# A hybrid attention and MLP block on eight cores: FF1 in tiles of 512 tokens, another staging of W_ff1, early activation-table loads, and a new instruction order

## The chip, the cores and the metric

The kernel runs on all 8 cores of one Trainium2 chip. Each core takes one batch element (8192 tokens of width 1024), and the cores exchange nothing. The metric is the device time of the slowest core in microseconds. TensorE (PE) multiplies; VectorE (DVE), ScalarE (ACT) and GpSimd (POOL) do the elementwise work; SyncE (SP), ACT and POOL also issue DMAs.

## The reference, cut to what matters

```python
proj = einsum('bsd,de->bse', x, w_in)                 # 1792 columns: q 512 | k 128 | v 128 | u 512 | v_g 512
attn = banded_window_attention(q, k, v, sink)         # |t-s| <= 128, ALiBi, 8 query heads on 2 kv heads, sink logit
sgu  = gelu(u) * (W_s @ LN(gelu(v_g)) + b)            # per chunk of 128 positions, 8 channel groups
mix  = concat(RMSNorm(attn), RMSNorm(sgu)) @ w_out
x1   = LN1(ALPHA * x + mix)
out  = LN2(ALPHA * x1 + relu(x1 @ w_ff1)**2 @ w_ff2)  # D_FF = 4096
```

## The kernel before

**Stages.** A block is 128 tokens; there are 64 of them on a core. For each block, `front` makes the products with w_in (q at L681, k and v at L687 and L689, u and v_g at L695 and L697), `sgu` the spatial gating (the spatial product at L713), `attention` the scores (L738), their bias (DVE, L744), exponentials (ACT, L747) and the product with v (L751), and `mix` transposes the two halves on PE (L776), copies them out (DVE, L779), multiplies by w_out (L782) and does LN1. x1 goes to DRAM twice, in f32 (x1s) and in bf16 (x1h). FF1 reads x1h back through a transposing DMA (L806), 256 tokens at a time: for each tile i, 32 chunks of 128 hidden columns, each 8 matmuls of 256 columns (L829), two chunks side by side in one PSUM bank; ACT takes the relu out of the bank (L833), and DVE (L835) or ACT (L838) squares it; h goes to DRAM (hsc) in one DMA of 256 KB for four chunks (L839). When all fronts and all of FF1 are done, FF2 (L867) runs over 32 tiles of 256 tokens with w_ff2 in SBUF: 64 matmuls of 512 columns for each 128 tokens, then LN2 and the store.

**Order.** The program is recorded first. Each operation gets a priority `v` (a block number plus an offset such as `V_FF`, and for FF1 a lag in blocks) and a modelled duration. `Rec.schedule` is a list scheduler: it runs the record on modelled engines and DMA queues (`_d_pe`, `_d_dve`, `_d_act`, `_d_pool`, `HOP`, `TBL`, `DMA_FIX`, `DMA_RATE`) and writes down the order in which each engine took its operations. That order is emitted, with semaphore waits for the dependencies. On the chip each engine keeps to its order, so an instruction that waits holds up everything behind it on its engine.

**W_ff1.** It is loaded once, at the start, in 32 pieces of 512 KB on SP's queue (`load_w1`, L587), through three f32 staging buffers that lie over the three x1T buffers of FF1. DVE casts two pieces of three to bf16 (L592) and POOL the third (L590). w_out goes through the same buffers and a fourth (L661), cast by DVE (L663).

**Tables.** Exp and Gelu lie in different activation tables. A table is loaded (an ACT_TABLE_LOAD) in front of the first activation that needs it, so the load stands behind whatever that activation waits for: 63 loads at L700 (Gelu) and 63 at L747 (Exp).

**PSUM and residual.** FF1 uses two banks in turn. In FF2 the residual and result of 256 tokens is one buffer (x1r), so DVE's L874 for the second 128 tokens waits until POOL is done with the first 128 (L889).

The lines that decide these things, from the functions printed below:

```python
rd, wr = ([sg], [w1p[k], w1q[q]]) if r == 0 else ([sg, w1q[q]], [w1p[k]])     # L588, sg = w1st[k % 3]
R.at(2 * i + lag(i) + V_FF, 2.0, 72)                                          # L813, priority of FF1 tile i
for c in range(8)], [w1q[g]] + w1p[4 * g:4 * g + 4] + x1T[i % NX1],           # L831, FF1 waits for a quarter of W_ff1's column groups
```

## Time and profile before

| | |
|---|---|
| three runs, us | 2736.93, 2870.37, 3171.15 (median 2870.37) |
| profiled execution, us | 2747.33 |
| its span on the slowest core (core 2), us | 2745.7 |
| spans of cores 0 to 3 | 2741.4 to 2745.7, granted TensorE clock 0.973 to 0.977 |
| spans of cores 4 to 7 | 2726.5 to 2729.5, granted TensorE clock 0.985 |
| busy, share of the span | PE 96%, DVE 51%, ACT 40%, POOL 24% |

The span runs from the first to the last instruction of a core; 1.6 us lie around it. Busy time of PE counts modelled ends of pipelined matmuls, so time per matmul is read here from starts, or from counts in a stretch, not from the mean of one. The granted clock is TensorE's, as a share of full speed. An engine's idle time has the releaser beside it, the work whose end let it go on.

### The profile page before, as it was taken

To read this page: it belongs to the slowest core of one execution; us is meant where nothing else is said; L and a number is where in the kernel's file an instruction comes from. 1 tells how busy PE (TensorE), PEld (TensorE's weight loads), DVE (VectorE), ACT (ScalarE), POOL (GpSimd) and SP (SyncE) were. 2 spreads that over 40 slices of the span, in tenths; PEclk is the share of its full clock that TensorE was granted. 3 is DMA by queue.
4 is the path that set the end of the run, shared out by engine and by line. 5 is a ranking of instruction groups with operands and counts; after the bars stand their busy time and mean duration, and the time that the engine had idled before them with its cause. 6 is when DMAs were issued, how large, how long until landed. Compare 5 with 4: busy or idle time off the path is not lost.

```text
span 2745.7 us, 55945 instructions; the slowest of 8 cores (2726.5 to 2745.7 us)
## 1 busy us (share of the span) xinstructions
PE 2628.2 (96%) x20122; PEld 1684.9 (61%) x20332; DVE 1391.5 (51%) x2562; ACT 1091.1 (40%) x1853; POOL 662.8 (24%) x941
## 2 busy tenths in 40 slices
PE   4679999999999999999999999999999999999998
PEld 2347776776777677677777777864444444444443
DVE  5776667677667767767667673112122221122213
ACT  3345555655656565565656654520001100011000
POOL 1331212212112211211111111113234332344323
PEclk8789999999999999999999999999999999999987
DMA  8764434433433443343443336873445334354332
GB/s 257 223 158 120 110 103 112 117 97 109 124 109 101 112 117 105 105 120 103 116 116 96 116 102 150 180 192 123 141 166 177 130 129 163 138 184 146 132 107 77
DMA packets 181474, 362.53 MB, mean 132 GB/s; under 512 B 79696, under 2 KB 79696, under 8 KB 172112
## 3 DMA queue, kind: packets, MB, share of 16 engines
q1 hardware_dynamic: 141488, 224.97, 25.1%
q10 hardware_dynamic: 16528, 91.76, 9.9%
q0 software_dynamic: 23184, 42.22, 9.5%
q8 instruction: 164, 2.69, 0.4%
q14 instruction: 110, 0.90, 0.1%
HBM read 216.54 MB, written 150.99 MB: 134 GB/s over the span
## 4 chain that ended last, share of the span: by engine, by line
PE 90%; issue 2%; DVE 2%; DMA 2%; ACT 2%; POOL 1%; SPq 0%; DVEq 0%; POOLq 0%; ACTq 0%
PE psum L867 32%; PE psum L829 30%; PE psum L782 8%; PE psum L681 4%; PE psum L695 4%; PE psum L697 4%; PE psum L738 2%; PE psum L751 2%; PE psum L906 1%; DMA arena<-w_gu 1%; PE psum L776 1%; PE psum L687 1%; PE psum L689 1%; DMA arena<-w_ff 1%; PE psum L713 1%
## 5 line engine op out<-in xcount | busy, mean ns | idle before, releaser
L829 PE MATMUL psum<-arena 128*128 128x256 bf16 x8192 | 983.6, 273 | 4.1 <-ACT arena L833 1.5
L867 PE MATMUL psum<-arena 128*128 128x512 bf16 x3888 | 878.1, 384 | 5.7 <-DVE arena L874 0.9
L829 PEld LDWEIGHTS psum<-arena 128*128 128x128 bf16 x8192 | 771.3, 98 | 141.7 <-issue 42.4
L867 PEld LDWEIGHTS psum<-arena 128*128 128x128 bf16 x3968 | 390.0, 99 | 493.0 <-issue 58.1
L833 ACT ACTIVATE arena<-psum 128x512 f32<-128x512 f32 x512 | 302.9, 593 | 296.5 <-PE psum L829 287.7
L669 POOL TENSOR_SCALAR arena<-arena 128x1 f32<-128x1 f32 x320 | 78.1, 244 | 1405.2 <-DVE arena L880 462.5
L884 ACT ACTIVATE arena<-arena 128x1024 f32<-128x1024 f32 x62 | 77.0, 1241 | 814.3 <-DVE arena L882 441.4
L874 DVE SCALAR_TENSOR_TENSOR arena<-psum,arena 128x512 f32<-128x512 f32 x124 | 85.8, 692 | 614.3 <-PE psum L867 544.0
L747 ACT ACTIVATE arena<-arena 128x512 bf16<-128x512 f32 x380 | 231.6, 626 | 202.0 <-DVE arena L744 166.3
L744 DVE SCALAR_TENSOR_TENSOR arena<-psum,arena 128x512 f32<-128x512 f32 x380 | 249.1, 678 | 7.8 <-PE psum L738 7.1
L782 PE MATMUL psum<-arena 128*128 128x512 bf16 x960 | 226.5, 388 | 14.1 <-DVE arena L779 6.8
L835 DVE TENSOR_TENSOR arena<-arena 128x512 bf16<-128x512 f32 x256 | 175.4, 685 | 120.2 <-ACT arena L833 111.1
L670 POOL TENSOR_TENSOR arena<-arena 128x1 f32<-128x1 f32 x320 | 220.4, 689 | 44.1 <-POOL arena L669 2.2
L681 PE MATMUL psum<-arena 128*128 128x128 bf16 x2048 | 162.6, 222 | 20.9 <-ACT arena L616 16.9
L782 PEld LDWEIGHTS psum<-arena 128*128 128x128 bf16 x1024 | 100.5, 99 | 126.4 <-issue 24.2
L838 ACT ACTIVATE arena<-arena 128x512 bf16<-128x512 f32 x256 | 159.9, 625 | 22.3 <-ACT arena L833 1.3
L887 POOL TENSOR_TENSOR arena<-arena 128x1024 f32<-128x1024 f32 x62 | 131.6, 2122 | 117.6 <-ACT arena L884 117.6
L681 PEld LDWEIGHTS psum<-arena 128*128 128x128 bf16 x2048 | 132.1, 99 | 37.3 <-issue 32.4
L889 POOL TENSOR_TENSOR arena<-arena 128x1024 f32<-128x1024 f32 x62 | 131.5, 2122 | 4.7
L697 PE MATMUL psum<-arena 128*128 128x512 bf16 x496 | 120.0, 383 | 10.2 <-DVE arena L614 7.8
L785 DVE SCALAR_TENSOR_TENSOR arena<-psum,arena 128x512 f32<-128x512 f32 x128 | 88.5, 692 | 65.4 <-PE psum L782 63.8
L695 PE MATMUL psum<-arena 128*128 128x512 bf16 x464 | 113.0, 383 | 6.7 <-DVE arena L614 2.8
(84 smaller groups left out, 2030.0 us busy)
## 6 DMA issues: line engine op xcount, KB each, us to landing
hsc<-arena SPq DMA_DIRECT2D x256, 256.0 KB, 2.3
arena<-hsc ACTq DMA_DIRECT2D x58, 1024.0 KB, 5.2
arena<-x SPq DMA_DIRECT2D x64, 512.0 KB, 4.8
x1s<-arena SPq DMA_DIRECT2D x64, 512.0 KB, 2.7
out<-arena SPq DMA_DIRECT2D x31, 1024.0 KB, 4.8
arena<-x1s ACTq DMA_DIRECT2D x29, 1024.0 KB, 5.4
arena<-xt POOLq DMA_DIRECT2D x64, 256.0 KB, 5.0
arena<-w_ff SPq DMA_DIRECT2D x32, 512.0 KB, 5.5
```

What stands on the lines that cost most here:

```text
L670: R.pool(lambda e: e.tensor_tensor(out=outb.ap, in0=outb.ap, in1=mhalf.ap, op=ALU.pow), [outb, mhalf], [outb], 50)
L681: R.pe(lambda e, ic=ic, pq=pq: [e.matmul(pq.ap[:, ic * 128:(ic + 1) * 128], lhsT=w_in_q.ap[:, c, ic * 128:(ic + 1) * 128], rhs=xt.ap[:, c, :],
L695: R.pe(lambda e: [e.matmul(pgu.ap, lhsT=xt.ap[:, c, :], rhs=w_in_gu.ap[:, c, :], start=(c == 0), stop=(c == 7)) for c in range(8)], [xt, w ...
L697: R.pe(lambda e: [e.matmul(pgv.ap, lhsT=xt.ap[:, c, :], rhs=w_in_gv.ap[:, c, :], start=(c == 0), stop=(c == 7)) for c in range(8)], [xt, w ...
L744: R.dve(lambda e, j=j, h=h, sSb=sSb: e.scalar_tensor_tensor(out=sSb.ap, in0=psS[h].ap, scalar=0.125, in1=biasT.ap[:, j, h * 512:(h + 1) * ...
L747: R.act(lambda e, sSb=sSb, ptb=ptb: e.activation(out=ptb.ap, in_=sSb.ap, func=AF.Exp), [sSb], [ptb], 512, "el")
L782: R.pe(lambda e, hf=hf, pp=pp: [e.matmul(pp.ap, lhsT=mixT.ap[:, c, :], rhs=w_out_bf[c].ap[:, hf * 512:(hf + 1) * 512], start=(c == 0), sto ...
L829: R.pe(lambda e, fc=fc, ph=ph, z=z: [e.matmul(ph.ap[:, z * 256:(z + 1) * 256], lhsT=w1q[fc // 4].ap[:, c, (fc % 4) * 128:(fc % 4 + 1) * 12 ...
L833: R.act(lambda e, ph=ph, r_=r_: e.activation(out=r_.ap, in_=ph.ap, func=AF.Relu), [ph], [r_], 512)
L835: R.dve(lambda e, hk=h2[k], r_=r_: e.tensor_tensor(out=hk.ap, in0=r_.ap, in1=r_.ap, op=ALU.mult), [r_] + hg, [h2[k]], 512)
L838: R.act(lambda e, hk=h2[k], r_=r_: e.activation(out=hk.ap, in_=r_.ap, func=AF.Square), [r_] + hg, [h2[k]], 480)
L867: R.pe(lambda e, s_=s_, q=q: [e.matmul(ps[s_][hf].ap, lhsT=hb[fc // 16].ap[:, fc % 16, s_ * 128:(s_ + 1) * 128], rhs=w2c[fc // 4].ap[:, fc ...
```

## The change

FF1 is done in 16 tiles of 512 tokens in place of 32 of 256. A chunk of 128 hidden columns is now 8 matmuls of 512 columns that fill a PSUM bank alone, so a matmul has twice the columns and there are 4096 in place of 8192 (and as many weight loads). x1T has two buffers of 512 tokens. h of two chunks and 512 tokens goes to DRAM in two DMAs, one for each 256 tokens, with runs of 512 B in SBUF where the one DMA before had runs of 2 KB. ACT does all squares of tile 0; from tile 1 on DVE does every other one, as before.

W_ff1 goes through six staging buffers: two over the second x1T buffer, four over the space of w1q[6] and w1q[7], which are filled last. ACT casts 16 pieces, DVE 8, POOL 8. Four of the eight w_out casts go to ACT, and ACT copies q out of PSUM for blocks 0 to 6.

Where the planner switches ACT's table, it now puts a one-element activation of the new table into ACT's order at the time when ACT comes free, so that the load stands in front of the wait.

The planner's durations, and the priorities and lags of FF1, are other numbers. In FF2 the residual is tracked in halves of 128 tokens.

```diff
-HOP = 80.0
+HOP = 140.0
 TBL = 1283.0
+TINY = 190.0
-    return sum((c / 2.4 + 2.5) if c >= 128 else 31.0 for c in cols)
+    return sum((c / 2.4 + (4.0 if c > 256 else 5.5)) if c >= 128 else 31.0 for c in cols)
-    return 230.0 + 0.833 * n
+    return 180.0 + 0.85 * n
...
-            if e == "act" and o.tbl is not None:
+            if e == "act" and o.tbl is not None and o.tbl != tblstate[0]:
+
+                w = Op()
+                w.eng, w.fn, w.is_dma, w.signal, w.ticket, w.sem, w.semval = "act", self.warm[o.tbl], False, False, None, None, None
...
+                w.fin = efree[e] + TBL + TINY
+                streams[e].append(w)
                 tblstate[0] = o.tbl
...
-    LAG0, LAG1, GROW = 2, 6, 2
+    HX0 = 8
+    LAG0, LAG1, STEP = 0, 4, 3
...
-    NX1 = 3
+    NX1 = 2
...
-        ap = A.alloc(BF16, [8, 256])
+        ap = A.alloc(BF16, [8, 512])
...
+    s67 = [[Buf(w1q[q].ap.rearrange("p c n -> p (c n)")[:, h * 2048:(h + 1) * 2048].bitcast(F32), f"st{q}{h}") for h in range(2)] for q in (6, 7)]
+    slots = w1st + s67[1] + s67[0]
...
+    def cast(k, rd, wr, out, src):
+        if k % 4 == 1:
+            R.dve(lambda e: e.tensor_copy(out=out, in_=src), rd, wr, 1024, 2)
+        elif k % 4 == 3:
+            R.pool(lambda e: e.tensor_copy(out=out, in_=src), rd, wr, 512)
+        else:
+            R.act(lambda e: e.activation(out=out, in_=src, func=AF.Copy), rd, wr, 1024)
...
-        sg = w1st[k % NX1]
+        j = (k + 4) % 6 if k < 24 else (k % 4 if k < 28 else k % 2)
+        sg = slots[j]
...
-        R.dve(lambda e: e.tensor_copy(out=dst.ap, in_=pq.ap), [pq], [dst, gate[b]], 512)
+        if b < 7:
+            R.act(lambda e: e.activation(out=dst.ap, in_=pq.ap, func=AF.Copy), [pq], [dst, gate[b]], 512)
+        else:
+            R.dve(lambda e: e.tensor_copy(out=dst.ap, in_=pq.ap), [pq], [dst, gate[b]], 512)
...
-    def ff1(i):
-        R.tag = f"ff1{i}"
-        R.at(2 * i + lag(i) + V_FF, 2.0, 72)
+    def ff1(j):
+        R.tag = f"ff1{j}"
+        R.at(4 * j + lag(j) + V_FF, 4.0, 112)
...
-                for z in range(2):
-                    fc = 4 * g + 2 * k + z
-                    R.pe(lambda e, fc=fc, ph=ph, z=z: [e.matmul(
-                        ph.ap[:, z * 256:(z + 1) * 256], lhsT=w1q[fc // 4].ap[:, c, (fc % 4) * 128:(fc % 4 + 1) * 128], rhs=xt[:, c, :],
...
+                fc = 2 * g + k
+                R.pe(lambda e, fc=fc, ph=ph: [e.matmul(
+                    ph.ap, lhsT=w1q[fc // 4].ap[:, c, (fc % 4) * 128:(fc % 4 + 1) * 128], rhs=xt[:, c, :],
...
-            R.dma("sp", lambda e, hs=hs, g=g: e.dma_start(out=hsc[i, :, g * 1024:(g + 1) * 1024], in_=hs.ap),
-                  h2, [h_lt[i][g]], hkey, 262144)
+            for s_ in range(2):
+                i = 2 * j + s_
+                R.dma("sp", lambda e, hs=hs, g=g, i=i, s_=s_: e.dma_start(
+                    out=hsc[i, :, g * 512:(g + 1) * 512].rearrange("p (k t) -> p k t", k=2),
+                    in_=hs.ap.rearrange("p (k t) -> p k t", k=2)[:, :, s_ * 256:(s_ + 1) * 256]),
+                    h2, [h_lt[i][g]], hkey + ("a" if s_ == 0 else "b"), 131072)
...
-                    in1=yo.ap[:, s_, hf * 512:(hf + 1) * 512], op0=ALU.mult, op1=ALU.add), [ps[s_][hf], yo], [yo], 512)
+                    in1=yo.ap[:, s_, hf * 512:(hf + 1) * 512], op0=ALU.mult, op1=ALU.add), [ps[s_][hf], yl_], [yl_], 512)
```

**What moves on PE.** In the order of the kernel before, this is PE between the product with v_g and the spatial product that needs its LayerNorm, in the eleventh block with a mix (L695 and L697 are u and v_g, L829 is FF1, L738 the scores of attention, L713 the spatial product).

```order
L695 MATMUL psum<-arena 128x512 x8
L697 MATMUL psum<-arena 128x512 x8
L829 MATMUL psum<-arena 128x256 x32
L738 MATMUL psum<-arena 128x512 x2
L829 MATMUL psum<-arena 128x256 x8
L713 MATMUL psum<-arena 128x64 x8
```

And this is the same place two blocks later in the changed kernel (L736 and L734 are v_g and u, L867 is FF1, L777 the scores, L752 the spatial product).

```order
L736 MATMUL psum<-arena 128x512 x8
L734 MATMUL psum<-arena 128x512 x8
L777 MATMUL psum<-arena 128x512 x2
L867 MATMUL psum<-arena 128x512 x16
L777 MATMUL psum<-arena 128x512 x2
L867 MATMUL psum<-arena 128x512 x8
L752 MATMUL psum<-arena 128x64 x8
```

PE had 40 FF1 matmuls of 256 columns and a pair of scores to do while the gate's chain ran on the other engines; it now has 24 of 512 columns, as many as 48 of 256, and two pairs of scores.

**What moves on DVE at the start.** In the kernel before, DVE between two copies of `mix` (L779) while W_ff1 is loaded, with every cast of W_ff1 (L592) in its order; the rows are a piece of one block, from a copy on.

```order
L779 COPY arena<-psum 128x1024
L592 CAST arena<-arena 128x1024
L760 TENSOR_TENSOR arena<-psum,arena 128x256
L723 TENSOR_SCALAR arena<-arena 128x512
L744 SCALAR_TENSOR_TENSOR arena<-psum,arena 128x512
L785 SCALAR_TENSOR_TENSOR arena<-psum,arena 128x512
L592 CAST arena<-arena 128x1024
L785 SCALAR_TENSOR_TENSOR arena<-psum,arena 128x512
```

The changed kernel has this after the same copy (L818 is the copy, L608 a cast of W_ff1, L824 the residual of `mix`).

```order
L818 COPY arena<-psum 128x1024
L783 SCALAR_TENSOR_TENSOR arena<-psum,arena 128x512
L805 TENSOR_SCALAR arena<-arena 128x512
L608 CAST arena<-arena 128x1024
L762 TENSOR_SCALAR arena<-arena 128x512
L824 SCALAR_TENSOR_TENSOR arena<-psum,arena 128x512 x2
```

Between the first and the sixth copy of `mix`, DVE's order holds 21 casts of W_ff1 before and 7 now, no cast of w_out before and 1 now, 5 copies of q before and 1 now, 1 square of FF1 before and none now, 30 biased scores before and 29 now.

**What moves on ACT at the start.** The casts that DVE and POOL lose stand in ACT's order among the exponentials (L786) and the copies of q, k and v (L721, L730, L731); L612 is a cast of W_ff1, L576 the one-element activation that loads a table, and L739 and L740 are the Gelus.

```order
L612 ACTIVATE arena<-arena 128x1024 x4
L721 ACTIVATE arena<-psum 128x512
L730 ACTIVATE arena<-psum 128x128
L731 ACTIVATE arena<-psum 128x2x64
L576 ACTIVATE arena<-arena 128x1
L739 ACTIVATE arena<-psum 128x512
L740 ACTIVATE arena<-psum 128x512
L576 ACTIVATE arena<-arena 128x1
L786 ACTIVATE arena<-arena 128x512
```

Four casts, each behind a landing of W_ff1, now stand in front of the copy of q, and a table load in front of each wait for PE or DVE.

## Rows read from the trace of the kernel before

**Rows 1.** Page, parts 1, 2, 5: busy time, granted clock, an activation of 1024 columns.

```profile
PE 2628.2 (96%) x20122; PEld 1684.9 (61%) x20332; DVE 1391.5 (51%) x2562; ACT 1091.1 (40%) x1853; POOL 662.8 (24%) x941
PEclk8789999999999999999999999999999999999987
...
L884 ACT ACTIVATE arena<-arena 128x1024 f32<-128x1024 f32 x62 | 77.0, 1241 | 814.3 <-DVE arena L882 441.4
```

**Rows 2.** Stretches: length, busy us (count) of PE, PEld, DVE, ACT, POOL; clock, DMA share, GB/s.

```profile
60.00:194.00 134.00, 87.38 (x717) 51.85 (x725) 104.02 (x188) 54.37 (x96) 45.10 (x67) 0.78 0.75 205
200.00:300.00 100.00, 96.40 (x907) 71.27 (x912) 67.14 (x124) 56.67 (x103) 21.36 (x40) 1.00 0.44 112
300.00:1600.00 1300.00, 1281.15 (x12265) 960.18 (x12364) 898.76 (x1652) 768.79 (x1368) 246.58 (x504) 1.00 0.39 110
...
1674.00:1819.70 145.70, 144.80 (x1279) 119.66 (x1278) 31.89 (x46) 71.76 (x118) 19.08 (x35) 1.00 0.87 192
1819.70:2600.00 780.30, 775.27 (x3490) 346.74 (x3561) 169.39 (x328) 68.25 (x56) 267.34 (x216) 1.00 0.43 147
2620.00:2700.00 80.00, 79.47 (x301) 33.21 (x306) 15.42 (x30) 5.37 (x5) 21.21 (x19) 0.81 0.26 94
```

**Rows 3.** Timeline of DVE: starts (us) of the one copy that each `mix` makes.

```profile
72.57 0.69 DVE L779 COPY arena<-psum 128x1024 bf16<-128x1024 bf16 x1
...
194.54 0.69 DVE L779 COPY arena<-psum 128x1024 bf16<-128x1024 bf16 x1
...
294.45 0.69 DVE L779 COPY arena<-psum 128x1024 bf16<-128x1024 bf16 x1
321.66 0.68 DVE L779 COPY arena<-psum 128x1024 bf16<-128x1024 bf16 x1
...
526.41 0.68 DVE L779 COPY arena<-psum 128x1024 bf16<-128x1024 bf16 x1
552.79 0.69 DVE L779 COPY arena<-psum 128x1024 bf16<-128x1024 bf16 x1
```

**Rows 4.** DVE's groups of instructions between 72.5 and 194.6 us: casts of W_ff1.

```profile
L592 DVE CAST arena<-arena 128x1024 bf16<-128x1024 f32 x21 | 14.6, 697 | 3.1 <-DMA arena<-w_ff 3.1
```

**Rows 5.** The chain that ended last, in its first 200 us: start, us, what.

```profile
88.84 9.85 DMA arena<-w_ff
...
140.63 9.81 DMA arena<-w_ff
```

**Rows 6.** The chain in the block at 306 us, from v_g to the spatial product.

```profile
311.69 1.76 PE psum L697 x8
...
313.52 1.28 ACT L700
...
318.89 0.41 PE psum L713 x8
```

**Rows 7.** The chain in the block at 1290 us: single groups of matmuls.

```profile
1290.90 3.40 PE psum L782 x15
...
1295.19 0.87 PE psum L829 x8
...
1302.28 1.69 PE psum L695 x7
...
1304.33 1.74 PE psum L697 x8
...
1309.89 3.60 PE psum L829 x32
```

**Rows 8.** The chain in FF2, in the middle and near the end.

```profile
1875.53 10.84 PE psum L867 x49
...
2632.70 13.04 PE psum L867 x49
```

**Rows 9.** DMA queues (packets, MB, share): SP's, 1000 to 1100 us; ACT's, 2200 to 2400.

```profile
q1 hardware_dynamic: 7331, 8.40, 25.3%
...
q10 hardware_dynamic: 3796, 21.01, 31.3%
```

More of the change, by code:

```diff
@@ L525, in build_nc @@
     x1r.append(over("x1r2", F32, [2, D]))
+    x1rh = [[Buf(x_.ap[:, s_, :], f"x1rh{i}_{s_}") for s_ in range(2)] for i, x_ in enumerate(x1r)]
     if verbose:
@@ L559, in build_nc @@
     R.dve(lambda e: e.memset(mhalf.ap, -0.5), [], [mhalf], 1)
+    wscr = small("wscr", 2)
+    R.warm_dep = R.dve(lambda e: e.memset(wscr.ap, 0.0), [], [wscr], 1)
+    R.warm = {t: (lambda e, f=f: e.activation(out=wscr.ap[:, 1:2], in_=wscr.ap[:, 0:1], func=f)) for t, f in (("el", AF.Exp), ("gelu", AF.Gelu))}
     R.dve(lambda e: e.memset(epsB.ap, EPS / (ALPHA * ALPHA)), [], [epsB], 1)
@@ L901, in ff2_last @@
             p = s_
-            yh = [Buf(yo.ap[:, s_, hf * 512:(hf + 1) * 512], f"yh{s_}{hf}", extra=[yo.lt] if s_ == 0 and hf == 0 else []) for hf in range(2)]
+            yh = [Buf(yo.ap[:, s_, hf * 512:(hf + 1) * 512], f"yh{s_}{hf}") for hf in range(2)]
             for hf in range(2):
@@ L940, in build_nc @@
             attention(b - 1)
-        while fn < NI and 2 * fn + 3 + lag(fn) <= b:
+        while fn < NJ - 2 and 4 * fn + 5 + lag(fn) <= b:
             ff1_x(fn)
@@ L946, in build_nc @@
     small_dma("m_b2", B2, B2.ap, ln2_b.partition_broadcast(128), 524288)
-    for i in range(fn, NI):
+    for i in range(fn, NJ):
         ff1_x(i)
```

141 lines of the change are left out of this document (77 added, 64 removed).

## The prediction, made before the changed kernel ran

> **What bounds the kernel now.** Read first the page's busy times: PE works for 96% of the span, the next engine for 51% [rows 1]. So the question is when PE is not at its full pace, and how many matmuls it has. Read next the stretches [rows 2]. Between 60 and 194 us PE is busy for 87.38 of 134 us at a granted clock of 0.78, which is a mixture of its levels of 1.2 and 2.4 GHz, since it idles between short groups of matmuls; DVE is busy for 104.02, or 78%. From 200 to 1600 us PE is busy for 1377.55 of 1400 at 1.00, the level of 2.4 GHz. From 1674 to 1819.7 it does only FF1, from there only FF2, without a gap that counts. Near the end, between 2620 and 2700, the same stream of FF2 matmuls, with PE 99% busy before and after, has 0.81.
>
> The loss at the start comes from pace: the copy that each block's mix makes once starts at 72.57 and, five blocks later, at 194.54, so a block takes 24.4 us with almost no FF1 in it, where a steady block with 128 FF1 matmuls takes 552.79 - 526.41 = 26.4 [rows 3]. DVE is the engine with least room there, and the chain that ended last goes twice through a landing of W_ff1, for 9.85 and 9.81 us [rows 5]. After that PE is the bound, except for small stalls: in some blocks the same copy comes after 321.66 - 294.45 = 27.2 us [rows 3]. There the chain leaves PE after the product with v_g, waits for a table load of 1.28 us, goes through Gelu and LayerNorm, and comes back to PE at 318.89 [rows 6].
>
> **FF1 in 512 columns.** All 8192 matmuls of FF1 and their weight loads become 4096 of twice the columns; the columns in sum stay. In the stretch with only FF1, 1278 weight loads stand in 145.7 us, 114.0 ns each; in FF2, with 512 columns, 3561 stand in 780.3, 219.1 ns each [rows 2]. (The weight loads are counted because some matmul records are missing.) A pair of the old matmuls is 228.0, a new one 219.1, a gain of 8.9 ns. Seven eighths of FF1 lie among the other products, though, where single groups go at another pace: 8 matmuls of 256 columns in 0.87 us, or 32 in 3.60, which is 109 to 112.5 ns each; 32 of 512 columns (16 of mix in 3.40, two times 8 in 1.69 and 1.74) in 6.83, which is 213.4 [rows 7]. That is a gain of 4.1 to 11.6 ns for a pair. The ends are -1.4 ns (the fastest group of 256 columns against FF2's 219.1) and 11.6, so 6 us lost to 48 us won over 4096. I take 8 ns, next to the stretch with FF1 alone, where the line itself is measured: 33 us won. All of this is on the path, since PE is it.
>
> The Trainium skill (TensorE: Matmul & The Clock Gate, Back-to-back issue gap) speaks against so much: at full clock a matmul takes its columns plus about 2.5 ns, whatever their number. An estimate from it is 2 x 109.2 - 215.8 = 2.5 ns a pair, 10 us in all. The row of FF1 alone disagrees with it, since 114.0 is 7 ns over the columns; the groups of 0.87 us agree with it nearly.
>
> **The start.** DVE's work between the first and the sixth copy falls by 14 casts of W_ff1 at 0.697 us [rows 4], 4 copies of q, and a square and a biased score, and rises by a w_out cast, each taken at 0.69, the length of the copies in [rows 3]: 9.8 + (4 + 2 - 1) x 0.69 = 13 us less, of some 100. If DVE stays as full as it was, 78% of the time [rows 2], the five blocks get shorter by 13 / 0.78 = 17 us. I take 17. Both ends: with six staging buffers in place of three the two waits for W_ff1 on the chain may go too, some 10 us more, so 27 won; on the other side ACT now has four casts in a row in front of the copy of q, and each waits for a landing that was seen to take 9.8 us [rows 5], so the chain may lose 10 us there that DVE lost before. The range is 10 lost to 27 won. What is moved beside that: ACT is busy for 54.37 of the 134 us now [rows 2]; some 15 casts at up to 1.24, its time for 1024 columns in FF2 [rows 1], and 5 copies of half that add about 22, which fits in the shorter 117; SP's queue gets the same 32 pieces of W_ff1; the first x1T buffer is no longer staging, so the transposes for FF1's first tile need not wait for the last piece.
>
> **Table loads and the order.** Idle time of PE between 200 and 1600 us is 3.6 + 18.85 = 22.4 us [rows 2]. In the block of rows 6 the gate's chain takes from 311.69 + 1.76 = 313.45 to 318.89, 5.4 us, and PE had 40 FF1 matmuls (4.5 us) and a pair of scores to cover it. With the table loaded during the wait the chain is 5.4 - 1.28 = 4.2 us; the new order has 24 wide matmuls (5.2 us) and two pairs of scores in that place. So these stalls should go. In the blocks where FF1 advances by its lag, the cover is thinner, and I leave some. I take 13 of the 22 us. Both ends: 22 won, and 10 lost if the new order stalls elsewhere; the trace of before can't show an order that did not run. The planner's new numbers for costs change nothing else.
>
> **Writes of h.** The bytes stay; the runs in SBUF fall from 2 KB to 512 B, four packets for one. SP's queue between 1000 and 1100 us takes 0.253 x 16 x 100 = 405 us of engine time for 8.40 MB in 7331 packets, 48.2 ns per KB; ACT's queue in FF2 0.313 x 16 x 200 = 1002 us for 21.01 MB in 3796, 47.7 [rows 9]. So time goes with bytes and hardly with packets, and the cost is about nothing, beside PE's work. If it went by packets alone, 55 ns each, the stretch with only FF1 would be the place: its 39 groups have 384 packets more each, 936 on each of 16 engines, 52 us, and there DMA is busy for 0.87 of 145.7 us already [rows 2], so some 10 us have room and w_ff2 would be 42 us late. Bounds 0 and 42, taken 1, next to the rows per KB. W_ff2's loads keep their distance of 36 groups from FF2; their cover shrinks by about 9 us with FF1, and the same 1 us stands for that.
>
> **FF2 and the end.** The residual in halves takes away DVE waits that PE does not feel (PE idles for 5 of 780 us in FF2 [rows 2]): nothing. The stretch at 0.81 stays in the sum: 49 matmuls take 13.04 there and 10.84 before [rows 8].
>
> **Sum.** 2747.3 (the profiled execution, whose span is 2745.7) - 33 - 17 - 13 + 2 = 2686 us. The three runs shown have a median of 2870.37 and go from 2736.93 to 3171.15; the profiled execution is 0.4% above the lowest, and I predict for an execution like it. 2% of it, about what a measurement of this kernel can tell from no change, is 55 us, so the boundary is 2692.4, and the forecast is just past it.
>
> **Rivals.**
>
> *Groups among other products gain nothing.* If a group of 256 columns runs at 0.87 us for 8 wherever it stands between others, only the stretch with FF1 alone gains: 624 pairs x 8.9 ns = 5.6 us. Time: 2747.3 - 5.6 - 17 - 13 + 2 = 2714. For it: the many groups at 0.87; against it: the groups at 3.60 for 32 and the new matmul's own 213 ns in the same block [rows 7]. Chance 0.12. By the page's gap it would be 2709.
>
> *ACT takes DVE's place.* ACT's order is now behind landings at the start, and behind FF1's relus and squares later, so that the start and the stalls stay: 2747.3 - 33 + 2 = 2716. It decides if the casts hold up a block for more than the 3.4 us that DVE's relief gives it. For it: the landings of 9.8 us [rows 5]; against it: ACT would be at some 65% there, (54.37 + 22) / 117, below DVE's 78%. Chance 0.18.
>
> *The clock falls earlier: slower than before.* If denser FF1 brings the 0.81 that stood in the last 120 us to all of FF1's own stretch and FF2, 936 us, then at 13.04 / 10.84 = 1.20 [rows 8] that costs some 190 us less the part already there (20): 2686 + 170 = 2856. It decides when the low clock begins before about 2330 us, where the 60 us won are used up. For it: rows 2 show 0.81 under just such a stream. Against it: the same stream had 1.00 for 780 us. Chance 0.05. The Trainium skill (TensorE: Matmul & The Clock Gate, Seeing it yourself) tells of a limit that holds a whole die at 13/16 of its clock while its cores run dense matmuls; the trace agrees with the level, 0.81, but by that rule all of FF2 would have had it, and it did not.
>
> *The clock does not fall at the end.* 2686 - 20 = 2666. Chance 0.10.
>
> **How the numbers follow.** The forecast, all three gains at about their size, has 0.55, with its own range 2662 to 2710. The range 2650 to 2740 takes in the two rivals near 2715 and the one at 2666 and leaves out the low clock and the far ends of the bounds. Faster by over 2% is below 2692: two thirds of the forecast (0.37), the last rival (0.10), together 0.47. Slower by over 2% is the low clock and what stands near it, 0.06. The rest, 0.47, is within 2%.
>
> **What would show it.** In the changed kernel's profile: weight loads in the stretch with FF1 alone should come every 217 to 220 ns, and that stretch should last about 136 us. The sixth copy of mix should start at about 175 us in place of 194.54, with DVE near 78%. PE's idle time between 200 and 1600 us should be under 12 us, no block should wait behind a table load, and loads should stand in front of ACT's waits. FF2 should start at about 1758 us, 62 earlier, without a gap. The prediction is wrong if FF2 starts on time but runs at 0.81, if the copy of q waits behind casts on ACT, if FF2's first matmuls wait for w_ff2, or if PE's idle time is as large as before in other places.

## The result, and the profile after

The changed kernel takes 2722.55 us, the median of five executions (2718.57 to 2722.96), beside 2737.41, the median of five for the kernel before on the same chip. The ratio is 0.9947, with a 95% interval of 0.9929 to 0.9964: some 15 us, or 0.5%, won, where the forecast was 61. At 2% that is no difference. The profiled execution took 2718.57 us. (In some executions the cores of one die run at a lower granted clock for a stretch; the clearly longer ones are left out of the comparisons, and in the profile of the kernel before so are cores 0 and 1, some 15 us late that way.)

Page, parts 1 and 2, of the changed kernel:

```profile
PE 2607.8 (96%) x16236; PEld 1292.4 (48%) x16236; DVE 1364.9 (50%) x2522; ACT 1137.5 (42%) x2027; POOL 694.2 (26%) x939
PEclk8789999999999999999999999999999999999999
```

The changed kernel by stretches, with the columns of [rows 2]; FF1 stands alone from 1658 to 1811:

```profile
60.00:194.00 134.00, 91.88 (x727) 50.87 (x726) 93.24 (x169) 77.91 (x134) 37.55 (x63) 0.80 0.83 211
300.00:1500.00 1200.00, 1187.57 (x8676) 622.96 (x8675) 834.24 (x1530) 726.84 (x1372) 259.37 (x467) 1.00 0.46 111
1655.00:1730.00 75.00, 63.68 (x268) 27.16 (x267) 16.58 (x24) 28.04 (x47) 8.50 (x15) 0.91 0.82 171
1730.00:1805.00 75.00, 75.00 (x349) 34.04 (x348) 15.02 (x22) 39.73 (x66) 9.17 (x18) 1.00 0.89 192
1812.00:2600.00 788.00, 787.98 (x3603) 350.68 (x3602) 164.59 (x330) 69.22 (x57) 273.59 (x220) 1.00 0.43 149
2620.00:2700.00 80.00, 80.00 (x369) 35.88 (x368) 22.54 (x44) 7.45 (x6) 30.84 (x26) 1.00 0.23 85
```

Against [rows 2], two things stand out. At the end the granted clock is 1.00, where cores 2 and 3 of the kernel before had 0.81 (its other cores had 1.00 there too, so this is no effect of the change). And there is a hole that it did not have: 11.3 us of idle time, at a clock of 0.91, between 1655 and 1730, in FF1's own stretch. PE's timeline there (start, us, count, idle time before):

```profile
1658.22 15.70 PE L867 MATMUL psum<-arena 128*128 128x512 bf16 x72
1677.47 25.71 PE L867 MATMUL psum<-arena 128*128 128x512 bf16 x112 [3.55 <-ACT arena L871]
1708.89 13.24 PE L867 MATMUL psum<-arena 128*128 128x512 bf16 x48 [5.71 <-ACT arena L871]
1724.19 84.73 PE L867 MATMUL psum<-arena 128*128 128x512 bf16 x384 [2.07 <-ACT arena L871]
...
1811.48 10.85 PE L910 MATMUL psum<-arena 128*128 128x512 bf16 x49
```

PE waits for a relu, and the relu for squares that wait for a free buffer of h. The chain shows why (start, us, what; `hsc<-arena` is a write of h, `arena<-x1h` a transpose):

```profile
1666.62 9.10 DMA hsc<-arena
...
1689.45 6.60 DMA arena<-x1h
...
1696.12 8.63 DMA arena<-x1h
...
1704.81 3.50 DMA arena<-x1h
...
1708.39 4.08 DMA arena<-x1h
...
1713.43 9.02 DMA hsc<-arena
```

A write of h lands after 9 us; then SP's queue stands behind the four transposes of the last tile, one after another, and the next write again lands after 9. Three buffers of h, each filled in 3.5 us, cover some 10.

**Where the time went.** Four marks cut each execution: the start of the first, the sixth and the last copy of `mix` on DVE, and FF2's first matmul. The means over the undisturbed cores, in us (six cores of the kernel before, eight otherwise, four in the runs marked *):

| kernel | first to sixth | sixth copy at | sixth to last | last copy to FF2 | FF2 at |
|---|---|---|---|---|---|
| before | 123.0 | 194.0 | 1473.1 | 151.7 | 1818.8 |
| after | 120.2 | 193.9 | 1459.1 | 155.9 | 1808.9 |
| e1_narrow | 120.7 | 193.7 | 1467.0 | 153.7 | 1814.5 |
| e2_inline_tables | 124.5 | 198.7 | 1481.5 | 156.5 | 1836.8 |
| e8_old_durations | 118.4 | 193.1 | 1467.6 | 157.3 | 1818.0 |
| e4_start_on_dve | 130.2 | 201.2 | 1455.7 | 155.6 | 1812.5 |
| e5_three_slots | 113.6 | 186.4 | 1455.9 | 158.3 | 1800.6 |
| e10_no_staging * | 119.0 | 193.5 | 1455.5 | 157.6 | 1806.6 |
| e13_fill * | 119.6 | 192.6 | 1452.6 | 156.5 | 1801.7 |
| e3_h_long_runs | 120.7 | 194.6 | 1444.8 | 154.7 | 1794.2 |
| e6_long_ring_early | 120.9 | 193.8 | 1459.7 | 144.0 | 1797.5 |
| e7_own_gates | 120.7 | 193.9 | 1459.1 | 157.4 | 1810.5 |
| e9_w2_early | 120.0 | 193.4 | 1471.7 | 150.4 | 1815.5 |
| e12_ring_and_w2 | 121.3 | 193.8 | 1460.7 | 139.6 | 1794.1 |
| e15_no_last_transposes | 120.2 | 193.2 | 1459.1 | 145.8 | 1798.0 |
| e11_all_four | 115.0 | 186.9 | 1444.7 | 137.9 | 1769.5 |
| e14_all_and_fill | 119.4 | 192.3 | 1444.6 | 137.9 | 1774.8 |

The mixed part is the stretch from the sixth to the last copy, where the blocks and FF1 run side by side. So the change won nothing by the sixth copy, 14 us in the mixed part, and lost 4 between the last copy and FF2. FF2 itself is 3.2 us shorter: from its first matmul to the end 905.5 us on each core, 908.7 before (on the cores whose clock stays at 1.00). The sum, 13 us, fits the 15 measured. 2.8 us of it are two waits of PE in FF2 that the kernel before had and the changed kernel has not (here of core 6; who waited for whom: us in total, times, longest):

```profile
PE psum L906 <- POOL arena L889: 1.9, 1, 1.9
PE psum L867 <- DVE arena L874: 0.9, 1, 0.9
```

A group of FF1 among other products takes, in the chain of the changed kernel:

```profile
1601.87 1.73 PE psum L867 x8
...
1613.17 3.56 PE psum L867 x16
```

The group of 8 at 1601.87 is 216 ns for each, against 0.87 us for 8 of half the columns in [rows 7].

**A reading that misled.** The prediction counted 22.4 us of idle time of PE from 200 to 1600, on core 2. Cores 2 and 5 of the kernel before, 300 to 1500:

```profile
300.00:1500.00 1200.00, 1181.75 (x11313) 884.94 (x11405) 830.47 (x1528) 710.51 (x1264) 230.12 (x468) 1.00 0.39 110
...
300.00:1500.00 1200.00, 1188.17 (x11405) 884.99 (x11403) 829.99 (x1526) 709.22 (x1262) 230.19 (x468) 1.00 0.40 110
```

On core 2 there are 92 matmuls fewer than weight loads: records are missing, and 6.4 us of its 18.3 us "idle" are their gaps. Core 5 has all of them and 11.8 us; from 200 to 1600 it is 1400 - 1385.4 = 14.6. The changed kernel, with all records, has 12.4 from 300 to 1500. The stalls did not go. PE waits there for the gate's LayerNorm for 7.0 us in five waits (L752 behind DVE's L750), where it was 6.0 us in ten (L713 behind L711). One of the five, on the slowest core (start, us, what):

```profile
772.77 0.63 ACT L802 ACTIVATE arena<-arena 128x512 bf16<-128x512 f32 x1 [2.59 <-DVE arena L799]
773.51 1.28 ACT L576 ACT_TABLE_LOAD   x1
774.91 0.58 ACT L739 ACTIVATE arena<-psum 128x512 f32<-128x512 f32 x1
780.67 0.41 PE L752 MATMUL psum<-arena 128*128 128x64 bf16 x8 [1.41 <-DVE arena L750]
```

The product with v_g ends at 773.2, but ACT is still at attention's square (L802), for which it waited on DVE. So the table load comes after that product, and the Gelu (L739) 1.7 us behind it: the load is not early here. From 200 to 1600 us it ends over half a microsecond after the product in 22 of 55 blocks, and in all five that stall.

### The profile page after: what moved, and what is told of

It reads as the page before. It is cut to its first block, busy times and chain, and to the rows that moved or that the text cites. A ratio compares the mean times of both kernels' runs of the same rounds, so it can differ in the third digit from the quotient of the medians.

```text
span 2717.0 us, 48825 instructions; the slowest of 8 cores (2710.6 to 2717.0 us)
## 1 busy us (share of the span) xinstructions
PE 2607.8 (96%) x16236; PEld 1292.4 (48%) x16236; DVE 1364.9 (50%) x2522; ACT 1137.5 (42%) x2027; POOL 694.2 (26%) x939
## 4 chain that ended last, share of the span: by engine, by line
PE 90%; DMA 3%; ACT 2%; issue 2%; DVE 2%; SPq 1%; POOL 0%; DVEq 0%; ACTq 0%; POOLq 0%
PE psum L910 32%; PE psum L867 30%; PE psum L821 8%; PE psum L717 4%; PE psum L736 4%; PE psum L734 4%; PE psum L777 2%; PE psum L790 2%; PE psum L815 1%; PE psum L726 1%; PE psum L949 1%; PE psum L728 1%; DMA arena<-w_out 1%; ACT arena L786 1%; DMA arena<-x1h 1%
## 5 line engine op out<-in xcount | busy, mean ns | idle before, releaser
L867 PE MATMUL psum<-arena 128*128 128x512 bf16 x4096 | 946.0, 381 | 16.7 <-ACT arena L871 16.7
L910 PE MATMUL psum<-arena 128*128 128x512 bf16 x3968 | 868.9, 379 | 0.0
L910 PEld LDWEIGHTS psum<-arena 128*128 128x128 bf16 x3968 | 386.5, 98 | 481.7 <-issue 8.9
L867 PEld LDWEIGHTS psum<-arena 128*128 128x128 bf16 x4096 | 381.8, 98 | 467.7 <-issue 57.7
L786 ACT ACTIVATE arena<-arena 128x512 bf16<-128x512 f32 x380 | 230.5, 622 | 104.4 <-DVE arena L783 82.6
L706 POOL TENSOR_TENSOR arena<-arena 128x1 f32<-128x1 f32 x320 | 249.0, 778 | 47.7 <-POOL arena L705 1.8
L821 PE MATMUL psum<-arena 128*128 128x512 bf16 x1024 | 239.5, 388 | 11.8 <-DVE arena L699 7.0
L873 DVE TENSOR_TENSOR arena<-arena 128x512 bf16<-128x512 f32 x240 | 164.6, 686 | 152.9 <-ACT arena L871 102.2
L876 ACT ACTIVATE arena<-arena 128x512 bf16<-128x512 f32 x272 | 170.0, 625 | 31.8 <-ACT arena L871 30.4
L821 PEld LDWEIGHTS psum<-arena 128*128 128x128 bf16 x1024 | 100.8, 99 | 138.7 <-issue 23.9
L717 PEld LDWEIGHTS psum<-arena 128*128 128x128 bf16 x2048 | 133.8, 100 | 40.0 <-issue 21.6
L824 DVE SCALAR_TENSOR_TENSOR arena<-psum,arena 128x512 f32<-128x512 f32 x128 | 88.7, 693 | 89.9 <-PE psum L821 89.9
L736 PE MATMUL psum<-arena 128*128 128x512 bf16 x512 | 123.7, 383 | 6.7 <-DVE arena L647 6.7
```

The lines of the kernel that those rows point to most:

```text
L706: R.pool(lambda e: e.tensor_tensor(out=outb.ap, in0=outb.ap, in1=mhalf.ap, op=ALU.pow), [outb, mhalf], [outb], 290)
L717: R.pe(lambda e, ic=ic, pq=pq: [e.matmul(pq.ap[:, ic * 128:(ic + 1) * 128], lhsT=w_in_q.ap[:, c, ic * 128:(ic + 1) * 128], rhs=xt.ap[:, c, :],
L736: R.pe(lambda e: [e.matmul(pgv.ap, lhsT=xt.ap[:, c, :], rhs=w_in_gv.ap[:, c, :], start=(c == 0), stop=(c == 7)) for c in range(8)], [xt, w ...
L786: R.act(lambda e, sSb=sSb, ptb=ptb: e.activation(out=ptb.ap, in_=sSb.ap, func=AF.Exp), [sSb], [ptb], 512, "el")
L821: R.pe(lambda e, hf=hf, pp=pp: [e.matmul(pp.ap, lhsT=mixT.ap[:, c, :], rhs=w_out_bf[c].ap[:, hf * 512:(hf + 1) * 512], start=(c == 0), sto ...
L867: R.pe(lambda e, fc=fc, ph=ph: [e.matmul(ph.ap, lhsT=w1q[fc // 4].ap[:, c, (fc % 4) * 128:(fc % 4 + 1) * 128], rhs=xt[:, c, :], start=(c = ...
```

## The experiments

Each time is a ratio to the kernel before on the same chip; the changed kernel has 0.9947.

**e1_narrow: what are 512 columns worth?**

```diff
-ph.ap, lhsT=..., rhs=xt[:, c, :], ...) for c in range(8)]
+ph.ap[:, z*256:(z+1)*256], lhsT=..., rhs=xt[:, c, z*256:(z+1)*256], ...) for z in range(2) for c in range(8)]
```

> The changed kernel with each FF1 matmul of 512 columns issued as two of 256, in the same groups and the same order on every engine. By the forecast (8 ns for a pair wherever it stands) it is 33 us slower than the changed kernel, which is 1.2%. By the rival (a group of 8 among other products takes 8 x 108.9 ns in the trace of before and 8 x 216.0 ns in that of after, 1.8 ns for a pair, and only the last stretch, with FF1 alone, has 228 against 217 to 221) it is 6 us slower in the mixed part and 3 to 6 us in the last stretch, so 9 to 12 us, 0.3 to 0.45%. Weight loads double to 8192 by both.

Ratio 0.9970 [0.9950, 0.9989]: 6 us behind the changed kernel. FF2 starts 5.6 us later; the mixed part is 7.9 longer, and 2.2 of that is given back behind the last mix, where PE waits anyway. In the last stretch:

```profile
1730.41 85.67 PE L867 MATMUL psum<-arena 128*128 128x256 bf16 x768 [3.13 <-ACT arena L871]
```

That is 85.67 / 768 = 111.5 ns each, against 84.73 / 384 = 220.7 for 512: 2.4 ns for a pair, both behind a stall and with some of the lower clock in it. At a clock of 1.00 throughout (1735 to 1800 us, core 1) the starts lie 109.2 ns apart here and 215.8 in the changed kernel: 2.5 ns for a pair. The 8 ns of the forecast are refuted. The 114.0 of the kernel before [rows 2], at a clock of 1.00, was not the price of 256 columns. Its weight loads in that stretch, on core 5:

```profile
1707.85 3.40 PEld L829 LDWEIGHTS psum<-arena 128*128 128x128 bf16 x32 [0.22 <-issue]
1711.47 3.40 PEld L829 LDWEIGHTS psum<-arena 128*128 128x128 bf16 x32 [0.22 <-issue]
```

Once in 32 matmuls, a group of four chunks, PE pauses: one matmul, which waits for a relu, starts 237 ns behind the one before it in place of 109, and five lose more. The pauses are 6 of 142 us, and the profile counts 0.8 us of idle time there, since the modelled end of a matmul covers the rest. With the same columns in operations of 16, e1 has no such pause.

**e2_inline_tables and e8_old_durations: table loads and order.** The first leaves out the small activations ahead of time, the second puts all planner durations back to the old ones.

```diff
-                streams[e].append(w)
```

> The changed kernel without the small activations that load a table ahead of time; everything else stands in the same order on every engine, so each load now comes with the first Gelu or Exp that needs it, behind its wait. By the forecast (the loads stood in the gate's chain) PE's idle time between 200 and 1600 us goes up from 13 us to near the 22 us of the kernel before, and the time by about 9 us. By the rival (the new order alone gave the 9 us) neither moves by more than 3 us.

```diff
-HOP = 140.0
+HOP = 80.0
...
-    return 180.0 + 0.85 * n
+    return 230.0 + 0.833 * n
```

> The changed kernel ordered with the durations of the kernel before (table loads still ahead of time). By the forecast the order made with durations from the trace takes stalls out between 200 and 1600 us, so without it PE's idle time there rises from 13 to some 18 to 22 us and the time by 5 to 9. By the rival (the gain is the early table loads alone, which gave 25 us as the run without them showed) the time moves by less than 4 us either way.

Ratios 1.0052 [1.0022, 1.0082] and 0.9985 [0.9974, 0.9995]: 28 and 10 us behind the changed kernel. From 300 to 1500 us the first has 24.9 us idle, the second 16.3 (cores with all records):

```profile
300.00:1500.00 1200.00, 1175.13 (x8572) 615.76 (x8570) 827.25 (x1511) 698.39 (x1258) 259.12 (x461) 1.00 0.45 109
```

```profile
300.00:1500.00 1200.00, 1183.72 (x8611) 617.67 (x8610) 833.98 (x1514) 718.44 (x1361) 249.76 (x463) 1.00 0.46 110
```

The early loads are worth three times what I expected of them and the durations what I expected, in the new order. Both theories of e2 missed. The new order with loads in line stalls twice as much as the old one did (24.9 against 11.8), so the early loads pay mostly for the order that came with them, and both together have as much idle time as the kernel before.

**e4_start_on_dve, e5_three_slots, e10_no_staging, e13_fill: what sets the pace of the first blocks?**

```diff
-        if k % 4 == 1: ... DVE ...  elif k % 4 == 3: ... POOL ...  else: ... ACT ...
+        if k % 3 == 2: ... POOL ...  else: ... DVE ...
...
```

> The changed kernel with the casts of W_ff1 on DVE and POOL as before (two of three on DVE), all of w_out's on DVE and all copies of q on DVE; six staging buffers stay. By the forecast DVE is the engine that sets the pace of the first blocks, so some 14 casts and 7 copies of 0.7 us more cost 13 to 17 us at the sixth copy of mix (194.3 us in the changed kernel). By the rival (the blocks at the start go by their chain through PE, DVE, ACT and POOL at a low clock, and by landings, and DVE has room) the sixth copy moves by less than 5 us either way.

Ratio 0.9963 [0.9943, 0.9983]. The sixth copy comes 7.3 us later, between the two theories: the casts on ACT in place of DVE are worth that much, half of what the forecast had.

```diff
-        j = (k + 4) % 6 if k < 24 else (k % 4 if k < 28 else k % 2)
+        j = k % 3 if k < 28 else k % 2
```

> The changed kernel with three staging buffers for W_ff1 in place of six (four for w_out, as before); casts as in the changed kernel. With the casts back on DVE the sixth copy of mix came at 204.1 us, 10 us later than with the kernel before, which had the same casts and three buffers. If the six buffers cost these 10 us (more landings in flight beside x, x1h and w_out), then with three the sixth copy comes at 182 to 188 us, 7 to 12 earlier than 194.3, and the time falls by that. By the rival (the buffers do nothing; the order of the casts does) it stays within 3 us of 194.3.

The sixth copy comes 7.5 us earlier, at 186.4, as expected for six buffers that cost time, and FF2 8.3 earlier in the mean. The ratio is 0.9948 [0.9926, 0.9970] all the same: the time is that of the slowest core, which stalls 16.9 us behind its last mix here. That the buffers' landings are the cause is not shown by this alone, since the order moved with them.

```diff
-                for _ in range(32):
+                for _ in range(4):
```

> The changed kernel with only the first 4 of W_ff1's 32 pieces loaded and cast; FF1 uses that eighth for all of its products, so most of FF1's weights are left out and all its matmuls stay. This shows what staging W_ff1 costs at the start. If the staging (landings and casts) sets the pace of the first blocks, the second to fifth copy of mix, 23 us apart in the changed kernel, come 18 us apart or less, and the fifth, at 171.1, comes 15 us or more earlier. By the rival (the blocks go by their own chain from engine to engine at a low clock) they stay over 21 us apart and the fifth copy moves by less than 8 us.

```profile
60.00:194.00 134.00, 94.20 (x725) 51.35 (x725) 87.65 (x161) 64.94 (x122) 29.69 (x56) 0.80 0.46 110
```

The DMA share falls from 0.83 to 0.46, and the sixth copy stays where it was (193.5). The fifth comes 2.8 us earlier (167.7 in the mean of four cores, 170.5 in the changed kernel). Its time is 2716.6 us, from one execution. The staging of W_ff1 is not what sets the pace from block to block.

```diff
+            o = R.pe(lambda e: [e.matmul(psH[1].ap, lhsT=w_in_q..., rhs=w_in_gu..., start=True, stop=True) for c in range(2)], ...
```

> The changed kernel with some 120 matmuls of 512 columns added that compute nothing used: they write a bank that FF1 has not begun to use, and stand where PE would idle in the blocks 1 to 5. If the low clock in the chain of the first blocks sets their pace (the 16 matmuls of a mix take 5.1 to 5.7 us there and 3.45 later), the granted clock between 60 and 180 us rises from 0.80 to 0.95 or more and the sixth copy of mix comes 8 to 15 us before 194.3, in spite of the 26 us of added work. By the rival (the blocks go by waits between engines and by landings, and PE's own pace has room) the sixth copy stays within 4 us of 194.3 or comes later.

```profile
60.00:120.00 60.00, 47.79 (x354) 24.12 (x357) 40.62 (x73) 37.79 (x61) 18.41 (x30) 0.94 0.92 281
120.00:180.00 60.00, 47.71 (x391) 26.88 (x398) 43.59 (x82) 32.67 (x58) 16.17 (x29) 0.94 0.66 175
...
98.00:119.00 21.00, 18.73 (x152) 9.92 (x152) 16.30 (x31) 13.60 (x24) 8.55 (x13) 1.00 0.99 249
119.00:140.50 21.50, 18.23 (x150) 9.76 (x150) 19.52 (x38) 14.50 (x27) 7.13 (x13) 1.00 0.91 245
140.50:168.00 27.50, 19.59 (x139) 10.23 (x140) 15.77 (x29) 11.88 (x22) 8.28 (x12) 0.77 0.71 156
```

The clock rose to 0.94 (core 0, the first two lines), and the sixth copy came only 1.3 us earlier. But that does not clear the low clock. The other lines are three blocks of core 1. The two with 24 added matmuls each ran at 1.00; in the mean such blocks took 20.7 and 21.4 us, where the changed kernel has 24.0 and 23.0. The third, with six of them, fell to 0.77 and took 26.9 in place of 21.8, which undid it. The order moved too, and e5 has blocks of 22.3 and 20.7 us there without added work, so what the clock is worth stays open. The ratio, 0.9922 [0.9908, 0.9936], is 7 us better, but that came later, with another order (the mixed part is 6.5 us shorter).

**One link at the start that the record does show.** The pieces of w_out go through the same staging buffers as W_ff1, and the first `mix` cannot multiply before the last of them is cast (L699). PE at that place, on the slowest core of the changed kernel and of e5:

```profile
82.58 5.42 PE L821 MATMUL psum<-arena 128*128 128x512 bf16 x16 [6.96 <-DVE arena L699]
...
76.46 6.44 PE L821 MATMUL psum<-arena 128*128 128x512 bf16 x16 [3.38 <-DVE arena L699]
```

In the mean over the cores of the table the last piece of w_out lands at 64.4 us in the kernel before, 78.7 in the changed kernel and 72.1 in e5, and this multiplication starts at 72.0, 80.7 and 75.3. From its start to the sixth copy it is 122.0 us before, 113.2 in the changed kernel, 111.1 in e5 and 120.9 in e4. So the casts that left DVE did shorten the blocks, by 8.8 us, and the late w_out took that back. What sets the pace after it stays open.

**e3_h_long_runs, e6_long_ring_early, e7_own_gates, e9_w2_early, e12_ring_and_w2, e15_no_last_transposes: the hole behind the last mix.**

```diff
-            for s_ in range(2): R.dma("sp", ... out=hsc[i, :, g * 512:(g + 1) * 512] ..., 131072)
+            R.dma("sp", ... out=hsc[j, :, g * 1024:(g + 1) * 1024], in_=hs.ap, ..., 262144)
```

> The changed kernel with h kept in DRAM by tiles of 512 tokens: one write of 256 KB for a group, in runs of 2 KB, and FF2 reads its half of a tile in runs of 512 B. If the short runs (or the two writes in place of one) are what holds up FF1 after the last mix, PE's idle time between 1655 and 1730 us falls from 11.3 us to under 3 and FF2 starts about 15 us earlier; the time falls by that, if FF2 bears the short runs on its side. By the rival (the ring of three groups waits because SP's queue and the W_ff2 loads hold the writes up, whatever their runs) the idle time stays above 8 us.

Ratio 0.9890 [0.9853, 0.9927], 16 us better, but not there: stalls of 1.7, 7.3 and 6.1 us stay behind the last mix. Neither the short runs nor the two writes are their cause. The gain is in the mixed part, 14.3 us shorter, where PE has hardly any idle time left:

```profile
300.00:1500.00 1200.00, 1199.35 (x8789) 629.55 (x8787) 840.77 (x1550) 732.02 (x1388) 256.04 (x471) 1.00 0.42 112
```

With one write for a group the planner gave another order on all engines, so 12 us of stalls in the changed kernel are a matter of order. Whether the short runs have a part in it the run can't tell.

```diff
-    HX0 = 8
+    HX0 = -6
```

> The changed kernel with the ring of eight buffers for h taken up 14 groups earlier, 38 groups before FF2, just behind the last mix, in place of 24 groups before. If the ring of three is too short for writes of h that land after 9 us, PE's idle time between the last mix and FF2, which is 12.2 us, falls under 3 and FF2 starts 10 to 17 us earlier (the low clock behind the stalls goes too). By the rival (SP's queue stands still for longer than any ring covers) the idle time stays above 8 us.

```profile
1658.44 69.23 PE L867 MATMUL psum<-arena 128*128 128x512 bf16 x320
1735.74 68.66 PE L867 MATMUL psum<-arena 128*128 128x512 bf16 x304 [8.07 <-ACT arena L871]
```

Ratio 0.9903 [0.9886, 0.9920], 12 us better, FF2 11.4 earlier: but one stall of 8.1 us is left on the slowest core, behind four transposes that land one after another (17.4, 7.5, 5.6 and 5.7 us) and a write of h that takes 13.7. So each theory has half.

```diff
-                  [x1h_lt[m]], [dst, xgate[j]] ...
+                  [x1h_lt[m]], [dst, xgate[j][s_]] ...
```

> The changed kernel with a gate of its own for each of the four transposes of a tile; before, the four write one gate and so each waits on SP's queue until the one ahead of it has landed (6.6, 8.6, 3.5 and 4.1 us in the last tile), with writes of h behind it. If that wait holds the writes up, PE's idle time between 1655 and 1730 us falls from 11.3 to under 6 us (the first stall of 3.6 us, behind the write of x1s, may stay), and the stalls on the squares of FF1 in the steady part (4 us) go. By the rival (the landings alone are too long for the ring) the idle time stays above 9 us. Between 300 and 1600 us the order moves on DVE and ACT too, so a few us of either sign may come from there.

```profile
1697.95 13.72 DMA hsc<-arena
```

The four transposes now go out together, and one write of h behind them takes 13.7 us to land: one stall of 13.7 us, behind two of under 2 us. The time (0.9970 [0.9928, 1.0013]) and FF2's start (1.6 us later) hardly move. It isn't the waiting on the queue alone; the DMA engines are full as well (a share of 0.98 from 1686 to 1698 us and 1.19 while that write is under way, at 115 and 126 GB/s).

```diff
-        i, g = divmod(16 * (NJ - 3) + 12 + k * 9 // 8, 16)
+        i, g = divmod(16 * (NJ - 3) + (k if k < 12 else 12 + k * 9 // 8), 16)
```

> The changed kernel with the first 12 of W_ff2's 32 pieces loaded some 12 groups of FF1 earlier, while the last blocks still run and the DMA engines are 0.3 to 0.5 busy; PE's order is the same. If full DMA engines behind the last mix are the cause (W_ff2, four transposes of a tile at once and the writes of h together: share 0.8 to 0.9, h landing after 9 us), PE's idle time between the last mix and FF2 falls from 12.2 to under 5 us and FF2 starts 7 to 16 us earlier. By the rival (the order on SP's queue holds the writes up) it stays above 9 us.

```profile
1632.60 9.30 DMA hsc<-arena
1642.67 0.69 DVE arena L818
1643.50 6.46 PE psum L821 x16
...
1660.67 6.69 DMA hsc<-arena
1667.72 0.69 DVE arena L818
```

FF2 starts 6.6 us later. The ratio, 1.0010 [0.9979, 1.0041], says 17 us, but four of its ten executions are some 25 us longer than the rest; the six at 2725 to 2730 us are some 6 us behind the changed kernel, as the table is. The hole moved with the loads: h now lands after 9.3 us while blocks still run, the square that waits for its buffer stands on DVE in front of `mix`'s copy, and PE waits there for 7.1 and 3.9 us; one stall of 6.5 us stays behind the last mix.

```diff
-    HX0 = 8
+    HX0 = -6
...
+        i, g = divmod(16 * (NJ - 3) + (k if k < 12 else 12 + k * 9 // 8), 16)
```

> The changed kernel with the long ring for h from the last mix on and the first 12 pieces of W_ff2 earlier, and nothing else. If the stalls behind the last mix come from landings of h of 8 to 14 us (full DMA engines) against a ring that covers 10 us, the two together leave under 2 us of idle time between the last mix and FF2; what is lost is then the 11 us of PE waiting behind POOL in the last two mixes that W_ff2 earlier brought by itself. By the rival (the writes in runs of 512 B are needed for the stall) a stall of over 5 us stays behind the last mix.

These are the edits of e6 and e9 together. PE's timeline:

```profile
1661.07 134.84 PE L867 MATMUL psum<-arena 128*128 128x512 bf16 x624
1795.74 64.46 PE L910 MATMUL psum<-arena 128*128 128x512 bf16 x294
```

No stall at all behind the last mix; ratio 0.9889 [0.9873, 0.9906], FF2 14.8 us earlier, and the waits in the last two mixes that e9 brought did not come (I had expected them to stay). A ring that covers the landing together with W_ff2's loads spread takes the hole away; either alone leaves part of it (e6, e9).

```diff
-        for s_ in range(4):
+        for s_ in range(4 if j < NJ - 1 else 0):
```

> The changed kernel without the four transposes of the last tile of 512 tokens (FF1 of that tile uses what tile 13 left in the buffer, so the last tile's input is left out); the order on PE, DVE, ACT and POOL is the same, and on SP only the first loads for FF2 move, by two groups. If the bunch of four transposes holds the writes of h up, on SP's queue and on the DMA engines, the second and third stall (5.7 us at 1703 and 2.1 at 1722) go, and of the 11.3 us of idle time between 1655 and 1730 us only the first, 3.6 us at 1674, stays: 3 to 5 us, and FF2 starts 8 to 12 us earlier. By the rival (W_ff2's loads and the writes fill the DMA engines without them) over 8 us stay.

```profile
1656.53 15.70 PE L867 MATMUL psum<-arena 128*128 128x512 bf16 x72
1678.65 15.64 PE L867 MATMUL psum<-arena 128*128 128x512 bf16 x64 [6.42 <-ACT arena L871]
1694.86 103.76 PE L867 MATMUL psum<-arena 128*128 128x512 bf16 x480 [0.57 <-ACT arena L871]
```

The stalls at 1703 and 1722 are gone, and FF2 starts 10.9 us earlier. So the bunch of four is the cause of these two. The first is 6.4 us here (3.6 in the changed kernel): 7.0 us in all on the slowest core, where 3 to 5 were expected. Its chain is a write of h, issued behind that of x1s, that lands after 12 us; why the kernel before had no such stall stays open.

**e11_all_four, and e14_all_and_fill.** The edits of e3, e5, e6 and e9 together, and the same with e13's matmuls.

```diff
+            R.dma("sp", ... out=hsc[j, :, g * 1024:(g + 1) * 1024], in_=hs.ap, ..., 262144)
+        j = k % 3 if k < 28 else k % 2
+    HX0 = -6
+        i, g = divmod(16 * (NJ - 3) + (k if k < 12 else 12 + k * 9 // 8), 16)
```

> Four of the single edits together: h in tiles of 512 tokens with runs of 2 KB, the long ring for h from the last mix on, three staging buffers for W_ff1, the first 12 pieces of W_ff2 earlier. If the stalls in the steady part (13 us, gone with the first edit's order), behind the last mix (12 to 17 us) and the 4 us at the start are separate, the time is some 2690 us, 30 below the changed kernel's 2722 and 45 below the kernel before. If they are not, or the order moves again, it stays above 2702.

> The version with four edits (fast runs at 2679 to 2681 us) with the same added matmuls. If the low clock at the start is what is left there, the time falls by 8 to 15 us, to some 2666 to 2672; if not, it stays at 2679 or gets longer by up to 10 us.

```profile
300.00:1500.00 1200.00, 1199.50 (x8774) 629.60 (x8773) 839.93 (x1549) 730.38 (x1386) 258.13 (x472) 1.00 0.43 112
...
1640.62 133.12 PE L867 MATMUL psum<-arena 128*128 128x512 bf16 x616
1773.58 86.70 PE L906 MATMUL psum<-arena 128*128 128x512 bf16 x396
```

Ratio 0.9817 [0.9785, 0.9849] for the four, 50 us below the kernel before, where 45 were expected; whether that is more than 2%, the interval can't tell. FF2 starts 39 us before that of the changed kernel: the stalls are separate, and those behind the last mix and in the mixed part are gone. With the added matmuls it is 0.9830 [0.9808, 0.9852]: no gain, and the sixth copy comes 5.4 us later.

## Why the prediction was wrong

The time lies inside the range of 2650 to 2740 us, but the gain is a quarter of the forecast, and no term of the sum came out at its size.

**FF1 in 512 columns: 33 us forecast, some 10 found for the columns.** Among other products e1 gives 7.9 us for 3425 pairs, 2.3 ns each. For FF1 alone the gain was there, and more: without stalls 624 matmuls take 134.67 us (e12), 215.8 each against 228.0, or 12 ns, 7.6 us in all. Of these 12 ns 2.5 are the columns; the rest is the pause once in 32 matmuls, which e1 does not have either. The hole swallowed the 7.6 us. The step that failed is the choice of "8 ns, next to the stretch with FF1 alone, where the line itself is measured": the 114.0 ns there are 109 and the pauses. The groups of 0.87 us in [rows 7], which I set aside as the rival's, were the right row for seven eighths of FF1: 108.9 ns each, against 216 for 512 columns in a group of 8 that takes 1.73. The upper end of 11.6 ns was a misreading, too: the 213.4 ns count 32 matmuls where [rows 7] show 30 records, x15 and x7 among them, and complete groups of 512 columns take 216 to 218 ns each. The rule of the Trainium skill (TensorE: Matmul & The Clock Gate, Back-to-back issue gap), which that section gives for an isolated matmul and by which I estimated 10 us in all, agrees with both starts, 109.2 and 215.8, to half a nanosecond. *Groups among others gain nothing* is the rival that came nearest: 2.3 ns a pair where it had none.

**The start: 17 us forecast, 0 found.** DVE's work fell nearly as counted: 93.2 us in place of 104.0 [rows 2]. Two steps failed. One is "if DVE stays as full as it was": its share fell to 70%, and the blocks gained 8.8 us from it, not 17 (e4 loses 7.7 of them again). The other is a term that the sum puts at nothing: w_out goes through the same buffers, and its last piece landed 14 us later, so that the first mix multiplies 8.7 us later. The prediction had six buffers as a gain of up to 10 us; going back to three won 7.5 (e5). That the two cancel to nothing is chance. *ACT takes DVE's place* named the outcome, not the cause: giving the casts back to DVE makes it worse (e4), and no matmul of the changed kernel waits for a copy of q on ACT between 73 and 194 us.

**Table loads and the order: 13 us forecast.** The stalls stayed: 11.8 us before, 12.4 after, 300 to 1500. Two steps failed. One is the sum of "22.4 us idle", a third of which are missing records. The other is "with the table loaded during the wait the chain is 5.4 - 1.28 = 4.2 us": in the five blocks that stall, ACT was not free during the wait, the load stayed in the chain, and from the end of the product with v_g to the spatial product it is 7.5 us. Early loads and durations both count in the new order (e2: 28 us; e8: 10), but it needs both to be no worse in idle time. Of the 14 us won in the mixed part 8 are the columns. It also took over 26 of FF1's matmuls of 256 columns (2.8 us), so some 9 came with the order: not through less idle time, but through smaller losses from one start to the next (a matmul of mix took 221.0 ns in the mean on core 5, 216.7 on core 1 of the changed kernel). The runs don't split them further.

**Writes of h: 1 us, bounds 0 and 42.** The place was right, FF1's own stretch with its DMA engines 0.87 busy; the mechanism was not. Bytes and packets are not it (e3). The stretch takes 155.9 us and, without stalls, 139.6 (e12): 16 us lost. The term that I left out is the four transposes of a tile in one bunch, with writes of h behind them and a ring of three that covers 10 us (e15, e7, e12). It has two of the three stalls; the first, 3.6 us behind a write that lands after 9.1, stays without them (e15).

**FF2 and the end: 0.** 3.2 us won, and the waits that went are those of which the prediction said that "PE does not feel" them (DVE's L874, POOL's L889); no run takes the halves of the residual out alone. "5 of 780 us" of idle time were mostly missing records (3490 matmuls to 3561 weight loads in [rows 2]), and the true waits, some 3 us, stand at FF2's first and last tile. The stretch at 0.81, kept in the sum, did not come back; that is why the forecast's base lay 10 us above the median of before.

## What to carry to other kernels

Before idle time of PE is made into a gain, compare the count of its matmuls with that of its weight loads in the same stretch, and take a core where they agree. Price an instruction from the starts inside its groups, not from a stretch where it also waits: a short pause need not show as idle time. An early load is early only if its engine is free at that time, so look at what stands in front of it. When a staging buffer changes, follow everything that goes through it. When a tile doubles, look at what now falls due at once (transposes, loads) and at the ring of buffers behind it: a ring must cover the landing at full DMA engines, not the median one.

## What the runs showed of the hardware

In the changed kernel a write of 128 KB that lands after 2.0 us in the mixed part (the median from 1600 to 1660 us) took 9 us behind the last mix, with W_ff2's loads and transposes about, and 13.7 behind four transposes issued together (e7). A matmul of 256 columns starts 109.2 ns after the one before it and one of 512 columns 215.8, at a granted clock of 1.00 (e1 and the changed kernel, 1735 to 1800 us). Leaving out the early ones of 128 table loads of 1.28 us, in the order that was made for them, costs 28 us (e2). Added matmuls raised the granted clock between 60 and 180 us from 0.80 to 0.94 (e13).
